# Stick-breaking weights from two sigmoids and a running product, in place of softplus, sum and exponential

**Profile.** The page is one execution under the profiler, slowest core; times in us unless marked ns, Lnnn a source line. Parts: engine busy times, 40 slices in busy tenths (PEclk is TensorE's granted clock), DMA queues, the critical chain, the costliest instruction groups (busy, mean ns, idle before and its releaser), DMA issues. The chain is left out here.

```text
span 3194.5 us, 49403 instructions
## 1 busy us (share of the span) xinstructions
PE 2974.8 (93%) x17560; PEld 2605.3 (82%) x17560; DVE 1812.4 (57%) x3313; ACT 971.6 (30%) x2197; POOL 675.1 (21%) x376
## 2 busy tenths in 40 slices
PE   6999999999899999999989999988989999999996
PEld 5877877756899999999988755554579999999996
DVE  4444477772765656565555255655366565656565
ACT  3443477760411111111131133455241111111112
POOL 2111111100432333232331100000043332333230
PEclk8998999999999999999999999999999999999998
DMA  2111111000111111111011100000011111111111
GB/s 94 41 50 57 49 35 37 27 18 27 66 42 48 40 47 46 42 45 43 27 52 34 46 9 8 7 11 26 23 60 41 47 40 47 40 47 42 45 33 56
DMA packets 52783, 127.38 MB, mean 40 GB/s; under 512 B 11760, under 2 KB 19968, under 8 KB 52640
## 3 DMA queue, kind: packets, MB, share of 16 engines
q1 hardware_dynamic: 44160, 108.33, 10.6%
q0 software_dynamic: 5312, 16.80, 1.5%
q10 hardware_dynamic: 3168, 0.18, 0.1%
HBM read 111.52 MB, written 13.76 MB: 39 GB/s over the span
## 5 line engine op out<-in xcount | busy, mean ns | idle before, releaser
L1474 PE MATMUL ps<-hh,wh 128*128 128x384 f32 (+1 forms) x2096 | 691.0, 330 | 13.7 <-DVE hl L182 7.6
L1474 PE MATMUL ps<-hl,wh 128*128 128x384 f32 (+1 forms) x2096 | 690.3, 329 | 0.0
L1474 PE MATMUL ps<-hh,wl 128*128 128x384 f32 (+1 forms) x2096 | 689.5, 329 | 0.0
L1608 POOL TENSOR_TENSOR wl<-raw,wh 128x1024 fp32r<-128x1024 f32 x132 | 382.4, 2897 | 1013.8 <-ACT wh L1542 1013.8
L1474 PEld LDWEIGHTS ps<-hh,wh 128*128 128x128 f32 x2096 | 396.3, 189 | 17.3 <-DVE hl L182 9.1
L1474 PEld LDWEIGHTS ps<-hh,wl 128*128 128x128 f32 x2096 | 396.7, 189 | 0.0
L1474 PEld LDWEIGHTS ps<-hl,wh 128*128 128x128 f32 x2096 | 395.0, 188 | 0.4
L1542 ACT ACTIVATE wh<-raw 128x1024 fp32r<-128x1024 f32 x132 | 138.6, 1050 | 428.0 <-PE pot L1508 295.8
L1552 ACT ACTIVATE tail<-u 128x2 f32<-128x2 f32 x88 | 17.9, 203 | 713.2 <-DVE u L1662 713.2
L1680 DVE SCALAR_TENSOR_TENSOR gates<-u,par,gates 128x1090 f32<-128x1090 f32 x88 | 203.8, 2316 | 3.1
L303 PE MATMUL pot<-hh_mix,wh_mix 128*128 128x384 f32 (+1 forms) x504 | 183.5, 364 | 12.2 <-DVE k_next L341 5.9
(11 more groups left out here) (327 smaller groups left out, 6173.4 us busy)
## 6 DMA issues: line engine op xcount, KB each, us to landing
raw<-in_ffn_w SPq DMA_DIRECT2D x132, 512.0 KB, 3.2
w<-in_w SPq DMA_DIRECT2D x64, 256.0 KB, 2.6
raw_mix<-in_w SPq DMA_DIRECT2D x12, 512.0 KB, 3.5
w<-in_w_out SPq DMA_DIRECT2D x16, 256.0 KB, 2.6
strip<-in_bias POOLq DMA_DIRECT2D x5, 640.0 KB, 4.3
x<-in_x SPq DMA_DIRECT2D x4, 768.0 KB, 9.3
out_y<-x SPq DMA_DIRECT2D x2, 1536.0 KB, 6.4
out_bv<-vt POOLq DMA_DIRECT2D x4, 512.0 KB, 3.0
```

The lines of the kernel that those rows point to most:

```text
L1474: mm = e.matmul(bank[:, 0:b - a], w[:, n % 3, k * P:(k + 1) * P], x[:, k, a:b], start=k == 0 and first, stop=k == KT - 1 and w is m.wl)
L1608: e.tensor_tensor(m.wl[:, n % 3, :], m.raw[:, n % 3, :], m.wh[:, n % 3, :].bitcast(F32), ALU.subtract).then_inc(self.low, 1)
```

**Timings so far.**

| | us |
|---|---|
| median of 3 runs | 3195.14 (3194.22 to 3196.95) |
| span of the profiled execution | 3194.5 |
| TensorE busy in the span | 2974.8 (93%) |
| VectorE busy | 1812.4 (57%) |
| ScalarE busy | 971.6 (30%) |
| GpSimd busy | 675.1 (21%) |

**Reference program.**

```python
def stick_breaking(q, k, v, q_pos, k_pos):
    z = jnp.einsum('bqhd,bkhd->bhqk', q, k, preferred_element_type=jnp.float32) * (q.shape[-1] ** -0.5)
    vis = k_pos[None, :] < q_pos[:, None]
    log_beta = jnp.where(vis, jax.nn.log_sigmoid(z), NEG_INF)
    log_keep = jnp.where(vis, jax.nn.log_sigmoid(-z), 0.0)
    later = lax.cumsum(log_keep, axis=3, reverse=True) - log_keep
    w = jnp.exp(log_beta + later)
    return jnp.einsum('bhqk,bkhd->bqhd', w.astype(v.dtype), v)
```

**Patch.** Per item ScalarE takes sigmoid(-z) and sigmoid(z), both straight from the scores in PSUM. VectorE scans sigmoid(-z) backwards to a running product (the scan's second operation, a minimum with the factor, changes no value, since the product is at most 1), and multiplies sigmoid(z) by the product shifted by one key. The column after an item holds 1, or the product carried from the cut before. Relu, cap, Exp, Ln, subtraction and the last Exp are gone. There are four work slots and four product slots in place of five and three. Turn, output and read come one step earlier; the read now stands ahead of the sigmoids in ScalarE's step, and VectorE does both of its operations on item s+2 in step s. Score matmuls wait for `stick` in place of `mid`. The table set preloaded for group B is that of the sigmoid.

```diff
@@ tensor
-        for s in range(-2, self.per + 4):
+        for s in range(-2, self.per + 3):
...
-            if s - 4 in self.ends:
-                self.pe_out(e, j, self.ends[s - 4], more)
-            if 0 <= s - 2 < self.per:
-                self.pe_turn_item(e, j, s - 2)
+            if s - 3 in self.ends:
+                self.pe_out(e, j, self.ends[s - 3], more)
+            if 0 <= s - 1 < self.per:
+                self.pe_turn_item(e, j, s - 1)
@@ pe_two_scores
         if i >= 4:
-            e.wait_ge(self.mid, j * self.per + i - 2)
+            e.wait_ge(self.stick, j * self.per + i - 2)
@@ scalar
-            self.sc_logs(e, j, s + 1)
-            self.sc_above(e, j, s + 2)
-            self.sc_exp(e, j, s - 1)
+            self.read_item(e, "s", j, s - 2, more)
+            self.sc_sigmoids(e, j, s + 2)
             if s == -2:
                 self.read_v(e, "s", j)
-            self.read_item(e, "s", j, s - 3, more)
-            if s - 5 in self.ends:
-                self.sc_output(e, j, self.ends[s - 5])
+            if s - 4 in self.ends:
+                self.sc_output(e, j, self.ends[s - 4])
...
+    def sc_sigmoids(self, e, j, i):
+
+        if i >= self.per:
+            return
+        m, (nq, w) = self.m, self.size(i)
+        z = m.ps4[i % 4][0:nq, 0:w]
+        e.wait_ge(self.scores, j * self.per + i + 1)
+        if i >= 4:
+            e.wait_ge(self.probs, j * self.per + i - 3)
+        e.activation(self.product(i)[0:nq, 512 - w:512], z, ACT.Sigmoid, scale=-1.0).then_inc(self.keep, 1)
+        if i >= 4:
+            e.wait_ge(self.turned, j * len(self.uses) + 4 + i - 3)
+        e.activation(self.work(i)[0:nq, 0:w], z, ACT.Sigmoid).then_inc(self.stick, 1)
@@ vector
-            self.ve_sum(e, j, s)
-            self.ve_cap(e, j, s + 2)
+            self.read_item(e, "v", j, s - 2, more)
+            self.ve_product(e, j, s + 2)
             if s == -2:
                 self.read_v(e, "v", j)
-            self.read_item(e, "v", j, s - 3, more)
...
+    def ve_product(self, e, j, i):
+
+        if i >= self.per:
             return
-        m, (nq, w) = self.m, self.size(i)
+        nq, w = self.size(i)
         t, h, a, b = self.items[i]
...
+        all_kept, wk = self.product(i)[0:nq, :], self.work(i)[0:nq, 0:w]
+        kept = all_kept[:, 512 - w:512]
+        initial = 1.0
         if not self.last(i):
             e.wait_ge(self.carried, j * len(self.carries) + self.carries.index(i - 2) + 1)
-            initial = carry
-        e.wait_ge(self.logs, j * self.per + i + 1)
-        e.tensor_tensor_scan(wk[:, ::-1], wk[:, ::-1], over[:, ::-1], initial, ALU.add, ALU.add).then_inc(self.mid1, 1)
+            initial = all_kept[:, 512:513]
+        e.wait_ge(self.keep, j * self.per + i + 1)
+        e.tensor_tensor_scan(kept[:, ::-1], kept[:, ::-1], kept[:, ::-1], initial, ALU.mult, ALU.min).then_inc(self.mid1, 1)
         e.wait_ge(self.mid1, j * self.per + i + 1)
         if i in self.carries:
-            e.tensor_copy(carry, wk[:, 0:1]).then_inc(self.carried, 1)
-            e.wait_ge(self.carried, j * len(self.carries) + self.carries.index(i) + 1)
-        e.tensor_tensor(wk, m.ps4[i % 4][0:nq, 0:w], wk, ALU.subtract).then_inc(self.mid, 1)
+            e.tensor_copy(self.product(i + 2)[0:nq, 512:513], kept[:, 0:1]).then_inc(self.carried, 1)
+        e.wait_ge(self.stick, j * self.per + i + 1)
+        e.tensor_tensor(wk, wk, all_kept[:, 512 - w + 1:513], ALU.mult).then_inc(self.probs, 1)
```

More of the change, by code:

```diff
@@ L433, in __init__ @@
         if kind == "B":
-            self.rest = sem("above_cut")
+            self.keep, self.stick = sem("keep"), sem("stick")
         self.turned, self.back_s, self.back_v = sem("turned"), sem("turned_read_by_scalar"), sem("turned_read_by_vector")
         self.scores = sem("scores")
-        self.v1, self.front, self.mid1, self.mid = sem("vector_part"), sem("front"), sem("mid_part"), sem("mid")
-        self.s1, self.logs, self.probs = sem("scalar_part"), sem("logs"), sem("probs")
+        self.v1, self.front, self.mid1 = sem("vector_part"), sem("front"), sem("mid_part")
+        self.probs = sem("probs")
         self.out, self.kept = sem("out"), sem("output_kept")
@@ L497, in wk @@
         m = self.m
-        if self.kind == "B":
-            return m.run[:, 0:1024] if u % 3 == 2 else m.wk[:, u % 3, :]
         if self.kind == "D":
@@ L538, in pairs @@
         if body == self.scalar:
-            e.preload_act_table_set("natural_log_exp_and_others")
+            e.preload_act_table_set("sigmoid_and_others" if self.kind == "B" else "natural_log_exp_and_others")
         if last:
@@ L635, in pe_scores @@
             e.wait_ge(self.front, j * UNITS + 2 * t - 2)
-        if self.kind in "BC" and t:
-            e.wait_ge(self.mid if self.kind == "B" else self.probs, j * UNITS + 2 * t + heads[0] - 1)
+        if self.kind == "C" and t:
+            e.wait_ge(self.probs, j * UNITS + 2 * t + heads[0] - 1)
         if nq < P:
             m.apart(e)
-        marked = self.kind == "B" or (self.kind == "C" and nq == P)
+        marked = self.kind == "C" and nq == P
         for c in range(0, w, 512):
@@ L652, in pe_scores @@
         for h in heads:
[L653 to L657, removed]
+            if marked:
                 e.matmul(m.ps[h][0:CHUNK, w - CHUNK:w], m.ones[:, 0:CHUNK], m.causal[:, P - CHUNK:P], start=True, stop=True,
@@ L707, in scalar @@
                 st.move_scalar(e, j + self.p0 + 1)
-            if kind == "B":
-                self.sc_rest(e, j, step + 1)
-                self.sc_sticks(e, j, step)
+            if kind != "A":
                 self.sc_weights(e, j, step + 1)
[L712 to L720, removed]
+            if step >= 2 and step % 2 == 0:
+                self.sc_output(e, j, step // 2 - 1)
+            self.read_unit(e, "s", j, step, more)
             if step == -1:
@@ L741, in wait_v_free @@
             e.wait_ge(self.kv_out, j * 64 + 64)
[L743 to L759, removed]
     def sc_output(self, e, j, t):
@@ L778, in sc_weights @@
         e.wait_ge(self.front, j * UNITS + u + 1)
[L779 to L783, removed]
+        if kind == "C":
             if u >= 2:
@@ L877, in vector @@
                 self.read_v(e, "v", j)
-            if kind != "B":
-                self.read_unit(e, "v", j, step, more)
+            self.read_unit(e, "v", j, step, more)
     def ve_front(self, e, j, u):
@@ L889, in ve_front @@
         e.wait_ge(self.scores, j * UNITS + u + 1)
-        back = {"A": 3, "B": 3, "C": 2, "D": 4}[kind]
+        back = {"A": 3, "C": 2, "D": 4}[kind]
         if u >= back:
@@ L902, in ve_front @@
                 e.tensor_scalar(neg, mx, m.sink[0:nq, u % 2:u % 2 + 1], -1.0, ALU.max, ALU.mult).then_inc(self.front, 1)
-        elif kind == "C":
+        else:
             e.tensor_reduce(mx, ps[0:nq, 0:w], AX.X, ALU.max).then_inc(self.mid1, 1)
@@ L906, in ve_front @@
             e.tensor_scalar(neg, mx, -C_SCALE, None, ALU.mult).then_inc(self.front, 1)
[L907 to L928, removed]
     def ve_scale(self, e, j, u):
@@ L1013, in __init__ @@
         self.carries = [i for i, x in enumerate(self.items) if x[2]]
+        assert all(i % 4 >= 2 for i in range(self.per) if not self.last(i))
     def last(self, i):
@@ L1020, in work, with product @@
     def work(self, i):
[L1022 to L1028, removed]
+        m, s = self.m, i % 4
+        return m.wk[:, s // 2, 512 * (s % 2):512 * (s % 2) + 512]
+    def product(self, i):
+        m, s = self.m, i % 4
+        return m.products[:, s, :] if s < 2 else m.run[:, 516 * (s - 2):516 * (s - 2) + 516]
     def results_at(self, step):
@@ L1124, in scalar @@
             st.wait_moved(e, j + self.p0)
-        for s in range(-2, self.per + 6):
+        for s in range(-2, self.per + 5):
             if more:
@@ L1144, in size @@
         return self.nq(2 * t), b - a
-    def sc_above(self, e, j, i):
-        if i < self.per:
-            m, (nq, w) = self.m, self.size(i)
[L1150 to L1169, removed]
+    def sc_sigmoids(self, e, j, i):
[10 more added lines that the diff above has]
+        e.activation(self.work(i)[0:nq, 0:w], z, ACT.Sigmoid).then_inc(self.stick, 1)
     def vector(self, e, j, more):
@@ L1175, in vector @@
             st.wait_moved(e, j + self.p0)
-        for s in range(-2, self.per + 6):
+        for i in (2, 3):
+            e.memset(self.product(i)[:, 512:513], 1.0)
+        for s in range(-2, self.per + 5):
             if more:
@@ L1201, in ve_sum @@
-    def ve_sum(self, e, j, i):
-        if not 0 <= i < self.per:
+    def ve_product(self, e, j, i):
+        if i >= self.per:
             return
-        m, (nq, w) = self.m, self.size(i)
+        nq, w = self.size(i)
         t, h, a, b = self.items[i]
-        wk, over = self.work(i)[0:nq, 0:w], self.above(i)[0:nq, 0:w]
-        carry = m.mx[0:nq, h:h + 1]
-        initial = 0.0
+        all_kept, wk = self.product(i)[0:nq, :], self.work(i)[0:nq, 0:w]
```

(8 more changed lines are left out.)

**Predicted.** TensorE was taken to bound the stage, idling only some 28 us. Extra bank waits of 15 and 7.5 us, less gains of 4.8 and 2.5, made +15 us on 3195: 3210 us, range 3182 to 3226.

**After the run.** Slower: a run takes 1.5% more time than it did.

| | before | after |
|---|---|---|
| median, us | 3196.05 (4 runs, 3194.22 to 3197.26) | 3242.97 (4 runs, 3237.59 to 3249.94) |
| span of the profiled execution, us | 3194.5 | 3241.3 |

The ratio of the times is 1.0148 (95% interval 1.0131 to 1.0165): slower by about 47 us. The direction was the forecast one, the size three times as large, and the time lies outside the range.

The account below looks back on a forecast made before the run.

Parts of the forecast that it names:

- the freed ScalarE and VectorE work is off the path: In group B, removing a Relu pass, Exp, Ln and VectorE's cap saves almost nothing directly, because ScalarE and VectorE have slack.
- 15 us of extra bank wait in the three pairs that project: TensorE's waits for the single projection bank rise from 12.2 to 27 us: nine leaves at 2.5, three at 1.5.
- 7.5 in the last: In the last pair, VectorE's leaves meet the same order about three times, adding 7.5 us.
- The price of a leave behind a blocked read: After the output matmuls, read, sigmoid, scan, multiply and leave, less TensorE's transposes meanwhile, cost about 2.5 us each time.
- the scan's 0.83 us: VectorE's scan, one link between the output matmuls and the emptied projection bank, was taken as 0.83 us.
- The other leaves: Three leaves in the projecting pairs, not held up by a blocked read, were priced at 1.5 us each.
- the scores' wait for the subtraction: Score matmuls on TensorE wait only for two sigmoids, no longer for the subtraction, saving 4.8 us.
- pairs that end one step earlier: The turn comes one step earlier, taking 2 to 3 us from the ends of the four pairs.
- The other side: VectorE reaches the leaves no later than before; gains stay, half the bank waits go: about 3182 us. Chance of faster: 0.25.

**Why the prediction was right in direction and wrong in size.**

**The main cause.** The change put two things in the wrong order at once. On ScalarE the read of a turned item, which at a new query tile waits for the output matmuls of the tile before, came ahead of the sigmoids. On VectorE the scan and the multiply, which need the sigmoid, came ahead of emptying the single projection bank. So, at each such tile, a projection could start only after output matmul, read, sigmoid, scan, multiply and leave (the emptying of the bank) had run one behind the other. TensorE's waits for that bank rose from 14.1 to 46.5 us. Behind 12 of the 15 that lasted over 2 us its mean granted clock was 0.50 to 0.68 for the next 5 us, and its matmuls in the stage took 22.8 us longer. With the leave moved ahead of the scan and nothing else, the bank waits were 4.2 us and the kernel took 3180.4 us in place of 3243.0.

**Right: the mechanism.** The prediction said that the freed ScalarE and VectorE work is off the path, and that VectorE's place for the leave and ScalarE's place for the read would stall TensorE at the bank. The trace shows that chain link by link, and putting either one right by itself took the loss away: 3180.4 us with the leave ahead of the scan, 3182.1 us with the sigmoids ahead of the read.

**Mis-sized: the stalls.** The forecast was 3210 us (3182 to 3226), the measured time 3243.0. The prediction's sum had 15 us of extra bank wait in the three pairs that project and 7.5 in the last. They were 19.9 (12.2 to 32.1) and 12.5 us (1.9 to 14.4): 32.4 against 22.5. The step that failed is which leaves cost. The price of a leave behind a blocked read was right: nine of them at 2.5 us were to make 22.5 us, and they made 22.9; in the last pair three were to make 7.5 us, and the three waits of over 2 us made 7.8. That is partly luck, since the links were not of the size taken: the scan's 0.83 us was the mean of a row that mixes shapes, and at 512 keys, where the wait was 3.1 us, it took 1.23 us, at 256 keys, where the wait was 2.2, 0.69; the leave took 0.55 us, not 0.4. The other leaves were priced too low. One in each projecting pair was taken as free of the blocked read, at 1.5 us, and cost 3.06 us: VectorE was still busy with the items before it, and the multiply took 1.57 us there, not 0.55, beside a GpSimd instruction. In the last pair the sum held three stalls; there were nine, and the other six, of 0.2 to 1.5 us, made 6.6 us.

**Left out: the clock.** The sum held waits alone and put the speed of the matmuls behind them at no change, without a reason. The same 2124 matmuls took 22.8 us longer, at a mean granted clock of 0.93 in place of 0.99: nearly as much as the whole extra idle time of 26.4 us. This is the largest term missed. With the leave moved ahead of the scan and the bank waits down to 4.2 us, the clock was 0.99 again and the busy time within 1.5 us of the kernel before.

**Gains.** The prediction took off 4.8 us for the scores' wait for the subtraction, and that wait went (5.1 us over the stage, with both of its rows). It took off 2.5 us for pairs that end one step earlier: the waits before output matmuls at the ends fell from 5.3 to 2.5 us, as forecast, but three new ones of 0.4 us inside the pairs left 1.6 net. The sum by measured terms: 32.4 + 22.8 - 5.1 - 1.6 = 48.5 us, against 49.2 in the stage.

**The other side.** The prediction's way to a faster kernel, in which VectorE reaches the leaves no later than before and half the bank waits go, did not happen. It does happen with both orders put right: bank waits of 1.5 us in place of 14.1, the kernel at 3170.1 us, 0.9919 of the time before, and the stage at 318.9 us in place of 342.0. So the two orders cost 73 us, and the rest of the change (the new arithmetic, and the turn one step earlier) is worth about 25.

**One order was enough to undo it.** With the sigmoids ahead of the read and VectorE left as changed, the bank waits were 10.3 us and the kernel took 3182.1 us. Each order alone leaves a chain that fits almost wholly beside TensorE's work; only together do they put it behind the output matmuls. The prediction described the joined chain, but priced a leave behind scan and multiply alone at 1.5 us. With the sigmoids first, six of the twelve leaves in the projecting pairs cost 1.1 to 1.7 us and the other six nothing; before that kernel ran, about 20 us of bank waits and 3200 us or more were expected of it.

**What to carry to other kernels.**

When an item's work gets shorter, write down for each in-order engine what now stands ahead of the instruction that frees a single buffer, and follow that back to the first wait on the bottleneck engine; if the chain closes on the same step, it is serial however idle the engines look. Put the release (empty the bank) and what feeds others (the sigmoid) ahead of work whose result is needed only steps later. And price stalls of TensorE of 2 to 3 us with the half-clock time that can follow them: here 15 waits of 2.1 to 3.1 us came with 22.8 us of longer matmul time, by estimate about 1.5 us for each wait.

**What the hardware showed that was not expected.**

The clock dropped behind short waits. Behind a wait of 3.13 us the granted clock stood at 0.50 for the next 2.6 us, and matmuls of 322 columns took 0.47 us in place of 0.31; behind one of 2.18 us (ended at 424.7 us) it also stood at 0.50 for the next 2 us. Behind three others (3.06 us at 542.5 us, 3.13 us at 596.9 us, 2.33 us at 658.6 us) it stayed at 1.00, as it did behind the waits of 1.5 us and less in the last pair. What tells these cases apart was not tried.

The new multiply reads both operands from SBUF, and all nine that began while GpSimd ran its two-operand instruction stretched; VectorE and GpSimd in the timeline of the changed kernel:

```profile
412.11 0.28 DVE L1135 TENSOR_TENSOR wk<-wk,products 128x128 f32<-128x128 f32 x1
...
413.19 1.27 POOL L323 TENSOR_TENSOR wl_mix<-w,wh_mix 128x512 fp32r<-128x512 f32 x1 [18.09 <-ACT wh_mix L317]
...
413.30 1.31 DVE L1135 TENSOR_TENSOR wk<-wk,products 128x128 f32<-128x128 f32 x1
```

The same shape took 0.28 us alone and 1.31 us beside it, and ended just after GpSimd did. The longest multiply of the stage took 1.58 us; the old subtraction, with one operand in PSUM, never took more than 0.69 us, and where it ran beside the same GpSimd instruction (412.5 us of the kernel before) its 128x128 form took 0.29 us. The old scan, with two operands in SBUF, stretched too: its 128x384 form took 1.85 us beside that instruction (435.5 us) and 0.95 otherwise. The Trainium skill, "GPSIMD Engine Reference", section 1 (Specifications), says that GpSimd shares its SBUF interfaces with VectorE, with contention for VectorE instructions with two SBUF inputs; the trace agrees, with 0.28 against 1.31 us.
